# The tap products of a 31-tap convolution: three tiles on VectorE and five on GpSimd, or all eight on GpSimd

**Profile.** How to read it: one execution, slowest core, us unless ns; L and a number is a source line. 1 busy time by engine, 2 the same in 40 slices (tenths; PEclk the granted TensorE clock), 3 DMA queues, 4 the chain that set the end, 5 groups by cost and what they waited for, 6 DMA issues and landing times.

```text
span 671.4 us, 10132 instructions; the slowest of 8 cores (660.7 to 671.4 us)
## 1 busy us (share of the span) xinstructions
PE 588.5 (88%) x4066; PEld 455.9 (68%) x4066; DVE 398.1 (59%) x750; ACT 231.9 (35%) x470; POOL 146.4 (22%) x144
## 2 busy tenths in 40 slices
PE   2999999999999999999999999994895997555664
PEld 1898899766999999999999989883621222111111
DVE  3747362463469999986443764247776664545444
ACT  4632452245554555534343726131211100000001
POOL 0000000000204444530013750014241442323200
PEclk9999999999999999999999998887675887999787
DMA  8931131233566666966899989995999999999994
GB/s 248 337 134 64 63 126 63 70 119 103 207 233 218 245 218 225 305 246 235 288 327 344 346 291 328 342 326 158 321 342 339 343 342 322 334 344 339 341 337 160
DMA packets 24399, 169.05 MB, mean 252 GB/s; under 512 B 2848, under 2 KB 2976, under 8 KB 4384
## 3 DMA queue, kind: packets, MB, share of 16 engines
q1 hardware_dynamic: 14848, 101.28, 44.2%
q0 software_dynamic: 9360, 67.11, 29.6%
q10 hardware_dynamic: 144, 0.01, 0.0%
HBM read 168.12 MB, written 0.26 MB: 251 GB/s over the span
## 4 chain that ended last, share of the span: by engine, by line
PE 70%; DMA 16%; DVE 7%; issue 2%; ACT 1%; another core or an unknown queue 1%; POOL 1%; SPq 0%; DVEq 0%; POOLq 0%
DMA gath<-in_experts,idx 15%; PE ps L1009 14%; PE ps L1355 9%; PE ps L997 7%; PE ps L1010 6%; PE ps L1069 5%; PE ps L1568 5%; PE ps L1038 5%; PE ps L1253 3%; PE ps L1557 3%; PE ps L1204 2%; DMA xT<-in_x 2%; PE ps L1269 1%; PE ps L1109 1%
## 5 line engine op out<-in xcount | busy, mean ns | idle before, releaser
L1568 PE MATMUL ps<-gath,weighed 128*64 128x512 f32 x256 | 83.0, 732 | 51.5 <-DVE weighed L2127 51.5
L2119 DVE CUSTOM_DVE_ANT_0 product<-gath,ps 128x1024 f32<-128x1024 f32 x64 | 78.2, 1221 | 58.6 <-DMA gath<-in_experts,idx 47.0
L1609 DVE TENSOR_TENSOR parts<-ring,parts 128x2048 fp32r<-128x2048 f32 x38 | 87.3, 2300 | 24.8 <-ACT parts L561 24.7
L1009 PE MATMUL ps<-hws,parts 128*128 128x384 f32 x352 | 101.3, 361 | 0.0
L1010 PE MATMUL ps<-hws,parts 128*128 128x192 f32 x352 | 88.4, 251 | 0.0
L528 POOL DMA_INDIRECT gath<-in_experts,idx x63 | 59.8, 950 | 123.1 <-PE ps L1568 98.0
L561 ACT ACTIVATE parts<-ring 128x2048 fp32r<-128x2048 f32 x38 | 72.4, 1908 | 31.7 <-PE ps L1010 19.4
L1568 PEld LDWEIGHTS ps<-gath,weighed 128*64 128x64 f32 x256 | 14.2, 152 | 81.5 <-DVE weighed L2127 78.7
L948 ACT ACTIVATE gelus<-dots 128x1 f32<-128x1 f32 x64 | 13.0, 203 | 160.3 <-DVE dots L2119 160.3
L1010 PEld LDWEIGHTS ps<-hws,parts 128*128 128x128 f32 x352 | 67.3, 191 | 0.0
L1009 PEld LDWEIGHTS ps<-hws,parts 128*128 128x128 f32 x352 | 66.1, 188 | 0.0
(11 more groups left out here) (285 smaller groups left out, 963.6 us busy)
## 6 DMA issues: line engine op xcount, KB each, us to landing
ring<-in_w_slots SPq DMA_DIRECT2D x83, 1024.0 KB, 7.5
extra<-in_w_slots SPq DMA_DIRECT2D x7, 1024.0 KB, 15.3
xT<-in_x SPq DMA_DIRECT2D x2, 512.0 KB, 10.5
xT<-in_x SPq DMA_DIRECT2D x1, 1024.0 KB, 13.1
bias<-in_rel_tiles SPq DMA_DIRECT2D x1, 1024.0 KB, 22.4
skT<-in_sub_keys SPq DMA_DIRECT2D x1, 1024.0 KB, 10.7
gath<-in_experts,idx POOLq DMA_INDIRECT x63, 25.7
cst<-in_cst SPq DMA_DIRECT2D x1, 512.0 KB, 18.8
```

The source lines that it names most:

```text
L1009: mm(to[:, 0:2 * WIN], high, x.rearrange("p a n -> p (a n)"), start=start, stop=False, skip_group_check=True)
L1568: last = mm(ps[OWN * half:OWN * half + OWN, 0, :], weighed[:, g % QUADS, :], gath[:, GATHER_BUFFERS[g % GATHERS], at:at + 512], start=Fals ...
L1609: dve.tensor_tensor(parts[:, BUFFER[g], :], ring[:, BUFFER[g], :], parts[:, HIGH[g], :].bitcast(F32), ALU.subtract).then_inc(sem("w_low"), 1)
L2119: dve.tensor_tensor_reduce(product[:, :], gath[:, b, 0:D], ps[:, SCORES + 2 * (g % 2):SCORES + 2 * (g % 2) + 2, :].rearrange("p a n -> p ( ...
```

**Starting point.**

| | before |
|---|---|
| time, median of 3 runs | 672.8 us (672.46 to 673.23) |
| time of the profiled execution | 673.53 us |
| span of its slowest core (core 4) | 671.4 us |
| spans of its eight cores | 660.7 to 671.4 us |
| TensorE busy | 588.5 us (88%) |
| VectorE busy | 398.1 us (59%) |
| ScalarE busy | 231.9 us (35%) |
| GpSimd busy | 146.4 us (22%) |
| mean memory traffic | 252 GB/s |

**Reference program.**

```python
def conformer_conv(val, gate, conv_w, conv_b, ln_g, ln_b, w_conv_out):
    u = val * jax.nn.sigmoid(gate)
    up = jnp.pad(u, ((0, 0), (CONV_WIDTH_2 - 1, 0), (0, 0)))
    y = lax.conv_general_dilated(
        up, conv_w[:, None, :], window_strides=(1,), padding="VALID",
        dimension_numbers=("NWC", "WIO", "NWC"), feature_group_count=CONV_CH_2) + conv_b
    y = jax.nn.silu(layernorm(y, ln_g, ln_b))
    return y @ w_conv_out
...
        conv_out = conformer_conv(glu_val, glu_gate, conv_w[l], conv_b[l],
                                  conv_ln_g[l], conv_ln_b[l], w_conv_out[l])
        q = rope(q.reshape(B, S, N_Q_HEADS, HEAD_DIM), positions)
...
        merged = jax.nn.sigmoid(g_conv) * conv_out + jax.nn.sigmoid(g_attn) * attn_out
        x = x + merged @ w_out[l]
        h2 = rmsnorm_2(x, norm2_g[l])
        x = x + peer(h2, w_peer_q[l], peer_sub_keys[l], peer_u[l], peer_v[l])
```

**Change tried.** GpSimd makes the products of all eight tiles, in order, in its loop over the tiles. VectorE only sums them. Operands, buffers and sizes are the same, and all products signal one semaphore.

```diff
-TAPS_ON_DVE = (3, 5, 7)
-TAPS_ON_POOL = [f for f in range(8) if f not in TAPS_ON_DVE]
...
-        def tap_products(f):
-            windows = u[:, f, HALO - TAPS + 1:HALO - TAPS + 1 + OWN]
-            windows = bass.AP(windows.tensor, windows.offset, [list(windows.ap[0]), [1, OWN], [1, TAPS]])
-            return taps[:, f % 2, :, :], windows, v("conv2", f * TAPS, TAPS).unsqueeze(1).to_broadcast([P, OWN, TAPS])
...
                 pool.tensor_tensor(u[:, f, 0:HALO], u[:, f, 0:HALO], v("halo", 0, HALO), ALU.mult).then_inc(sem("u"), 1)
-                if f in TAPS_ON_DVE:
-                    continue
                 pool.wait_ge(sem("u"), f + 1)
                 if f >= 2:
 
                     pool.wait_ge(sem("conv"), f - 1)
-                pool.tensor_tensor(*tap_products(f), ALU.mult).then_inc(sem("taps"), 1)
+                windows = u[:, f, HALO - TAPS + 1:HALO - TAPS + 1 + OWN]
+                windows = bass.AP(windows.tensor, windows.offset, [list(windows.ap[0]), [1, OWN], [1, TAPS]])
+                pool.tensor_tensor(taps[:, f % 2, :, :], windows,
+                                   v("conv2", f * TAPS, TAPS).unsqueeze(1).to_broadcast([P, OWN, TAPS]), ALU.mult
+                                   ).then_inc(sem("taps"), 1)
...
-            def products_here(f):
-                dve.wait_ge(sem("u"), f + 1)
-                dve.wait_ge(sem("conv"), f - 1)
-                dve.tensor_tensor(*tap_products(f), ALU.mult).then_inc(sem("taps_here"), 1)
-
             def conv_sum(f):
-                if f in TAPS_ON_DVE:
-                    dve.wait_ge(sem("taps_here"), TAPS_ON_DVE.index(f) + 1)
-                else:
-                    dve.wait_ge(sem("taps"), TAPS_ON_POOL.index(f) + 1)
+                dve.wait_ge(sem("taps"), f + 1)
                 dve.tensor_reduce(conv[:, f, :], taps[:, f % 2, :, :], AX_X, ALU.add).then_inc(sem("conv"), 1)
...
-            conv_sum(2)
-            for f in (3, 5):
-                products_here(f)
+            for f in range(2, 6):
                 conv_sum(f)
-                if f == 3:
-                    conv_sum(4)
-            products_here(7)
+
             conv_sum(6)
             conv_sum(7)
```

**Predicted.** The prediction took TensorE to set the time through its chain of matmuls from projections to routing. A stop of 1.3 us at the first layer mean, added to 672.8, gave 674.1 us, range 673.0 to 675.3.

**Outcome.** New time over old: 1.0021, so close to no change.

| | before | after |
|---|---|---|
| time, median of 10 runs each | 672.92 us | 674.11 us |
| ratio after to before, 95% interval | | 1.0021 (1.0012 to 1.0030) |
| time of the profiled execution | 673.53 us | 676.20 us |
| span of its slowest core | 671.4 us | 674.1 us |
| VectorE busy / GpSimd busy on that core | 398.1 / 146.4 us | 391.7 / 155.2 us |

The profiled execution of after is the longest of its ten, so its span is not the size of the change; the medians and the ratio are.

What follows compares the result with a forecast made beforehand.

Steps and rivals of the forecast that it cites:

- The path: TensorE's chain of waits, projections to routing, meets the convolution once, at the first layer mean; 1.35 us later there stops TensorE.
- one step of the sum: GpSimd's product starts from tile 2 at 375.82 to tile 7 at about 400.0 us, taken as 5 x 4.83.
- The mean had about 0.1 us to spare: At the first layer mean: VectorE's reduction ends at 406.44 us, TensorE starts at 406.62, so anything later stops TensorE.
- GpSimd's products pace the convolution, 4.83 us apart, and its end moves by 1.35 us: In the convolution: tile 7's product ends at 404.1 us, its sum at 406.35 against 405.0 before.
- TensorE stops for some 1.3 us: At the first layer mean: TensorE waits some 1.3 us for the later convolution, added to 672.8 us.
- The weight loads into the buffers under the taps move as well, by as much as TensorE does: Loads into the buffers under the taps wait for the last tap sum, so they move as much as TensorE.
- Nothing behind the mean gives it back: Gates, queries, routing and first gathers follow TensorE; the gather stage's end moves with its start, keeping the 1.3 us.
- The opposite way: GpSimd smoother without VectorE's products, later routing waits absorbing much: 672.7 us or below; chances within 0.2% 0.44, faster 0.06.
- VectorE had waits to spare, so taking products off it gains nothing: On VectorE: three products of 2.2 us leave an engine that had waits to spare.
- slower by over 0.2%: Outcome class for the whole kernel's time, given a chance of 0.50.

**Why the prediction was right.**

The prediction was 674.1 us, with 673.0 to 675.3; 674.11 us was measured, 1.2 us more than before (ratio 1.0021, 1.0012 to 1.0030, which is 0.8 to 2.0 us). The path was the forecast one. That even the last digit fits is luck: single executions of the changed kernel lie between 673.4 and 676.2 us, and one step of the sum was 0.2 us short.

The main cause is TensorE's stop at the first layer mean. With all eight products on GpSimd, TensorE stood idle there for 1.0 to 1.9 us on every core, where before the change six of the eight had waited 0.25 us or less and two, at full clock, 0.9. With the products left on GpSimd and only the mean put 6 of 8 steps into TensorE's next row product, the wait was gone on every core and the ratio to the kernel before was 0.9994 (0.9984 to 1.0003), on a chip at 0.81 of the clock like most cores here. With the kernel before left as it was and only the mean made 2.1 us later, by two repeats of VectorE's sum over the tiles into a scratch place, the time rose by 3.7 us (median; on a chip at full clock up to the mean, and in part through the clock, as told below).

- *The mean had about 0.1 us to spare.* Right for the clock at which the rows were taken. Before the change VectorE's sum over the tiles ended at 406.44 us and TensorE began the mean at 406.62; after it, with TensorE waiting, 0.14 us lay between the two (406.89 and 407.03). On cores at full clock there was nothing to spare: they waited 0.9 us already.
- *GpSimd's products pace the convolution, 4.83 us apart, and its end moves by 1.35 us.* Right in kind, a little short: the five steps from tile 2's to tile 7's product took 399.10 - 374.72 = 24.4 us, 4.88 each, and the last tap sum ended 1.6 us later (30.77 against 29.17 us from the start of tile 2's product).
- *TensorE stops for some 1.3 us.* Measured 1.43 us on core 4, with a median of 1.37 over the eight cores. That is a little less than the 1.6 us, since TensorE had not always been ready for the mean at the moment the sum used to be there. In a kernel with only tile 7's product moved, and so the last sum on time, it came to the mean by itself 30.8 to 31.3 us after tile 2's product, without a wait, and with the change 32.3 us after it.
- *The weight loads into the buffers under the taps move as well, by as much as TensorE does.* The load queue's wait for the last sum went from 2.1 to 3.7 us on core 4. No cost of it shows here: with the change kept and only the mean put later that wait was 3.8 us, and the time was that of before. With the loads alone made later, on a chip at full clock up to the mean, TensorE had to wait 0.6 us for one on one core of eight.
- *Nothing behind the mean gives it back.* Right as far as the two profiled executions can tell. The first gather of expert rows was issued 83.34 us after tile 2's product instead of 81.76, and from it to the end the medians over the cores are 212.6 and 212.4 us.
- *The opposite way: GpSimd freed of VectorE's products runs so smoothly that the time stays.* The hold-up was real and it did go. In the trace of before a halo multiply of 0.24 us ran beside VectorE's product and ended just behind it:

```profile
382.14 2.22 DVE L1909 TENSOR_TENSOR taps<-u,vec 128x1984 f32<-128x1984 f32 x1
382.35 2.11 POOL L504 TENSOR_TENSOR u<-u,vec 128x32 f32<-128x32 f32 x1
```

 After the change all eight took 0.24 or 0.25 us. The Trainium skill has a rule that bears on it (SBUF — State Buffer, "SBUF: two separate sides"): VectorE with two SBUF inputs and a GpSimd operation that reads SBUF take turns on a shared port pair, which the first of them holds for the whole instruction. This trace agrees: 382.35 + 2.11 is 0.1 us behind 382.14 + 2.22. What came back, 1.9 us here and 1 us at a gating multiply, is little beside 3 x 4.15 us of new products: GpSimd's busy time on core 4 still rose by 9.2 us (146.4 to 155.6).
- *VectorE had waits to spare, so taking products off it gains nothing.* Right: it lost 6.5 us of busy time on core 4 (398.1 to 391.6) and gained waits, since it now stands idle 2.6 to 2.8 us before each sum from the third on.

The forecast gave slower by over 0.2% a chance of one half. With a sum of 1.3 us on 672.8 that was as much as the rows allowed, and the measurement sits on that line.

**What to carry to other kernels.**

Before moving work to an engine that looks idle (GpSimd was busy 22% of the span), add up its new chain inside the stage and find the one point where the limiting engine meets it. Here 146 us of GpSimd work in 671 hid a stage in which eight products of 4.15 us, with the gating between them, make a path of 40 us (363.0 to 403.2) that leads to one matmul. A dependence that has become late by a microsecond can be cured on the waiting side: move the consumer behind some independent work. With that the changed kernel was as fast as the old one on a chip at 0.81 of the clock. On a chip at full clock, where TensorE comes to the mean sooner, a wait of 1.1 us was left, and the ratio of 1.0010 (0.9994 to 1.0027) leaves the gain open. Moving only the last tile's product, with no other edit, cost nothing that could be measured (1.0003, 0.9993 to 1.0013).

**What was not expected of the hardware.**

**A stop can also cost clock.** After the wait of 1.6 us at the mean on one core of the changed kernel, the granted clock was at its lower level, 1.2 GHz, and the stretch to the second mean took 6.06 us instead of 4.75. Windows of that core:

```profile
core 1: us, PE busy (x) PEld busy (x) DVE busy (x) ACT busy (x) POOL busy (x), PEclk, DMA share, GB/s
401.00:405.70 4.70, 3.12 (x48) 2.86 (x45) 3.23 (x2) 0.97 (x3) 0.88 (x1) 0.81 1.02 315
405.70:408.00 2.30, 2.29 (x28) 2.22 (x30) 1.70 (x3) 0.63 (x1) 0.00 (x0) 0.73 1.05 324
408.00:411.00 3.00, 3.00 (x32) 3.00 (x30) 1.32 (x2) 1.20 (x2) 0.00 (x0) 0.52 0.94 344
411.00:413.00 2.00, 2.00 (x28) 1.71 (x26) 0.29 (x1) 1.94 (x4) 0.00 (x0) 0.81 1.01 315
```

It hit one core of sixteen in the two traces of the changed kernel (waits of 1.0 to 1.9 us), one of eight with only tile 7's product back on VectorE (waits of 2.6 us), five of eight with the sum over the tiles made three times (waits of 3.0 us), and none in the kernel before. The Trainium skill (TensorE: Matmul & The Clock Gate, "What's actually happening") has a clock gate that sets TensorE's clock by how busy the engine has been recently. That each fall came right behind such a wait agrees with it. The length of the wait alone did not decide: cores that waited 1.64 and 1.89 us in the same execution kept their clock.

**The cost of a late mean was larger at full clock, and not all of it is explained.** On the chip at full clock up to the mean, the kernel whose sum over the tiles was made three times, its mean 2.1 us later, took 3.7 us more than the kernel before (medians), and the one with only tile 7's product back on VectorE, its mean 1.7 us later, 4.6 us more. In the first the fall of the clock adds 1.7 or 2.9 us on the five cores that it hit, which covers the rise. In the second four of six executions had two or four cores at 0.92 to 0.94 in the mean, and these took 674.4 to 676.5 us; the other two took 672.1 and 672.6, against 669.7 for before without such cores. Such cores are no sign of a late mean: they were there in four of 20 executions of before, in six of twelve with only the loads later, and in one of six with the sum made three times. The second kernel lost about 1 us beyond its late mean even without such cores. The fall of the clock may be in it, as one core of its profiled execution had it, but no trace of those two executions shows it. So this stays open, and so does how large the change itself would be there, as it was not timed on that chip.

**Cores of one die can hold different clocks.** In the profiled execution of the kernel before, cores 2 and 3 held a granted clock of 1.00 around the mean while the rest, cores 0 and 1 of the same die among them, were at 0.81: the two went from first to second mean in 3.98 and 3.99 us where the others took 4.75 to 4.78.
